# Issuing the experts' lower weights from ScalarE's queue, behind the eviction of the lower result

**Trace summary.** One profiled execution on the slowest core, in us unless ns is written; L12 is line 12 of the kernel. 1 busy time (PEld: TensorE's weight loads), 2 busy tenths in 40 slices (PEclk: granted clock), 3 DMA queues, 4 the chain that ended last, 5 costly groups with the idle time before them and its releaser, 6 DMA issues.

```text
span 1419.9 us, 20623 instructions
## 1 busy us (share of the span) xinstructions
PE 1329.0 (94%) x8397; PEld 655.9 (46%) x8398; DVE 494.0 (35%) x1061; ACT 187.2 (13%) x400; POOL 112.6 (8%) x159
## 2 busy tenths in 40 slices
PE   7999889999999899999999999999999999999996
PEld 6887776777688433333333333333333333233332
DVE  3554647444541513323222232223222322223223
ACT  3221112323310300000000000000000000000002
POOL 3002123330000000000000000000000000000000
PEclk9999999999999999999999999999999999999999
DMA  7433238183769899999999999999999999999993
GB/s 206 129 94 91 65 74 281 61 311 123 223 238 365 350 414 430 430 429 431 431 432 430 431 431 431 431 429 431 431 431 431 431 431 431 431 431 430 432 431 157
DMA packets 88212, 479.95 MB, mean 338 GB/s; under 512 B 13796, under 2 KB 54102, under 8 KB 63192
## 3 DMA queue, kind: packets, MB, share of 16 engines
q1 hardware_dynamic: 78808, 452.00, 78.3%
q0 software_dynamic: 7600, 25.45, 5.0%
q10 hardware_dynamic: 1744, 1.63, 0.4%
HBM read 478.60 MB, written 8.56 MB: 343 GB/s over the span
## 4 chain that ended last, share of the span: by engine, by line
PE 33%; DMA 31%; issue 1%; DVE 1%; ACT 0%; SPq 0%; DVEq 0%; POOL 0%; POOLq 0%; ACTq 0%
DMA ring<-in_w_up 30%; PE bank L2523 19%; PE bank L2544 8%; PE bank L2494 3%; PE bank L2536 1%; PE bank L2506 1%; PE bank L2476 1%; DMA ex_work<-scratch_h,ex_si 1%; PE bank L2482 0%; DVE x L2365 0%; PE bank L2104 0%; DVE ring L2430 0%; ACT ring L2331 0%; PE bank L2095 0%; ACT ex_work L2296 0%
## 5 line engine op out<-in xcount | busy, mean ns | idle before, releaser
L2523 PE MATMUL bank<-ring,ex_work 128*64 128x512 f32 x2032 | 459.1, 602 | 24.0 <-DMA ring<-in_w_up 23.8
L2523 PEld LDWEIGHTS bank<-ring,ex_work 128*64 128x64 f32 x2032 | 140.8, 138 | 327.3 <-issue 283.8
L2544 PE MATMUL bank<-ring,ex_work 128*64 128x512 f32 x1024 | 230.2, 603 | 0.0
L2376 DVE TENSOR_SCALAR ex_work<-bank 128x512 f32<-128x512 f32 x32 | 22.1, 692 | 401.4 <-PE bank L2523 401.4
L2365 DVE TENSOR_TENSOR x<-bank,x 128x512 f32<-128x512 f32 (+1 forms) x192 | 117.2, 670 | 100.4 <-PE bank L2494 100.4
L2544 PEld LDWEIGHTS bank<-ring,ex_work 128*64 128x64 f32 x1024 | 71.5, 138 | 156.5 <-issue 154.9
L2494 PE MATMUL bank<-ex_work,ex_back 64*128 64x512 f32 x384 | 91.1, 606 | 1.5 <-ACT ex_work L2296 1.5
L2250 POOL DMA_INDIRECT ex_work<-scratch_h,ex_si x31 | 31.7, 1022 | 598.3 <-PE bank L2476 597.5
L611 PE MATMUL bank<-hT,w_group 128*128 128x264 f32 (+1 forms) x336 | 75.8, 386 | 0.0
L2290 ACT ACTIVATE ex_work<-ex_work 128x512 f32<-128x512 f32 x32 | 20.1, 629 | 381.3 <-DVE ex_work L2376 381.3
L611 PEld LDWEIGHTS bank<-hT,w_group 128*128 128x128 f32 (+1 forms) x336 | 62.2, 186 | 12.7 <-issue 0.7
(11 more groups left out here) (498 smaller groups left out, 1212.1 us busy)
## 6 DMA issues: line engine op xcount, KB each, us to landing
ring<-in_w_up SPq DMA_DIRECT2D x127, 2048.0 KB, 23.3
ring<-in_w_down SPq DMA_DIRECT2D x64, 2048.0 KB, 26.8
w_group<-in_w_in SPq DMA_DIRECT2D x12, 1024.0 KB, 5.3
w_cmp<-in_w_in SPq DMA_DIRECT2D x8, 1024.0 KB, 8.7
ring<-in_w_out SPq DMA_DIRECT2D x8, 512.0 KB, 7.0
out_win_s<-in_state_win_kv POOLq DMA_DIRECT2D x1, 4088.0 KB, 30.5
x<-in_x_prompt SPq DMA_DIRECT2D x4, 512.0 KB, 5.2
win_rows<-in_state_win_kv SPq DMA_DIRECT2D x4, 512.0 KB, 5.3
```

The costliest lines, as they stand in the source:

```text
L2523: mm = mmul(banks[n // 2][lo:lo + SLOTS, :], B["xT"][:, k % 4, SLOTS * (k // 4):SLOTS * (k // 4) + SLOTS], (ninth[:, k, :] if e_ninth and ...
L2544: mm = mmul(banks[4][SLOTS * n:SLOTS * n + SLOTS, :], B["hT"][:, k % 4, SLOTS * (k // 4):SLOTS * (k // 4) + SLOTS], slot_of(8 + 4 * half + ...
```

**Starting point.**

| what | before |
|---|---|
| median of 3 runs | 1419.23 us |
| time of the profiled execution | 1421.6 us |
| its span | 1419.9 us |
| PE busy | 1329.0 us (94%) |
| DVE, ACT, POOL busy | 494.0, 187.2, 112.6 us |
| moved by DMA | 479.95 MB, mean 338 GB/s |
| queue of the weights (q1) | 452.00 MB |
| chain that ended last | PE 33%, DMA 31%, of it ring<-in_w_up 30% |

**Computes.**

```python
def clamped_swiglu(u):
    glu = jnp.minimum(u[..., :D_FF], SWIGLU_LIMIT)
    lin = jnp.clip(u[..., D_FF:], -SWIGLU_LIMIT, SWIGLU_LIMIT)
    return glu * jax.nn.sigmoid(SWIGLU_ALPHA * glu) * (lin + 1.0)

def moe_ffn(h, w_router, b_router, w_up, b_up, w_down, b_down):
    ...
    def expert_chunk(args):
        xc, e = args
        return clamped_swiglu(xc @ w_up[e] + b_up[e]) @ w_down[e] + b_down[e]
    ys = lax.map(expert_chunk, (xs, chunk_e)).reshape(slots, D_MODEL)
    out = jax.ops.segment_sum(ys * slot_w[:, None], slot_tok, num_segments=n + 1)[:n]
    return out.reshape(shp)

    # around it
    x = x + moe_ffn(rms_norm(x, norm_ffn), ...)
    y = rms_norm(x, norm_final)
```

**Modification.** SyncE keeps only the upper weights. ScalarE issues down(e + 2), both halves, on its own queue right after it has evicted the lower result of expert e (`rows(e)`), so the load no longer stands behind up(e + 2) part 3. ScalarE's loops go over pairs of experts now, since the place depends on whether the expert is even. The waits for the places' last use are the same or stricter: both halves wait for the whole product with down(e).

```diff
--- before.py
+++ after.py
@@ -2191,26 +2191,12 @@
                                          a["w_up"][0][bass.ds(e, 1), 256 * q:256 * q + 256, :].rearrange("e (p c) n -> (e p) c n", c=2)
                                          ).then_inc(ring_in[2 * q], 16)
 
-                    def down(e, half, wait):
-                        for j in range(2):
-                            slot = 8 + 4 * half + 2 * j
-                            if wait and j < 1:
-                                sp.wait_ge(S["down_used"], 1 * (e - 2) + j + 1)
-                            elif wait:
-                                sp.wait_ge(S["down_done"], e - 1)
-                            sp.dma_start(pairs[slot // 2][:],
-                                         a["w_down"][0][bass.ds(e, 1), 512 * j:512 * j + 512, :].rearrange("e (p b c) n -> (e p) b (c n)", b=2, c=2)
-                                         ).then_inc(ring_in[slot], 16)
-
                     up(1, True, (1, 2, 3))
                     up(2, True, first_free=True)
-                    down(2, 0, True)
                     up(3, True)
-                    down(3, 1, True)
                     with sp.Fori(2, NEXP // 2) as pair:
                         for half in range(2):
                             up(2 * pair + half, True)
-                            down(2 * pair + half, half, True)
                     def further(c, e, first):
                         if not first:
                             sp.wait_ge(down_done, c)
@@ -2295,20 +2281,37 @@
                             act.wait_ge(S["comb"], 3 * e)
                         nc.scalar.activation(B["y"][:], banks[4][:], ACT.Copy).then_inc(S["y_ready"], 1)
 
+                    def lower_next(e, half):
+                        act.wait_ge(S["down_done"], e - 1)
+                        for j in range(2):
+                            slot = 8 + 4 * half + 2 * j
+                            act.dma_start(pairs[slot // 2][:],
+                                          a["w_down"][0][bass.ds(e, 1), 512 * j:512 * j + 512, :].rearrange("e (p b c) n -> (e p) b (c n)", b=2, c=2)
+                                          ).then_inc(ring_in[slot], 16)
+
                     sigmoid(0)
                     turned_h(0)
                     sigmoid(1)
                     rows(0, False)
-                    with act.Fori(2, LATE) as e:
-                        turned_h(e - 1)
-                        sigmoid(e)
-                        rows(e - 1, True)
+                    lower_next(2, 0)
+                    with act.Fori(1, LATE // 2) as pair:
+                        for half in range(2):
+                            turned_h(2 * pair + half - 1)
+                            sigmoid(2 * pair + half)
+                            rows(2 * pair + half - 1, True)
+                            lower_next(2 * pair + half + 1, 1 - half)
                     turned_h(LATE - 1)
                     rows(LATE - 1, True)
-                    with act.Fori(LATE, NEXP - 1) as e:
-                        sigmoid(e)
-                        turned_h(e)
-                        rows(e, True)
+                    lower_next(LATE + 1, 1)
+                    with act.Fori(LATE // 2, NEXP // 2 - 1) as pair:
+                        for half in range(2):
+                            sigmoid(2 * pair + half)
+                            turned_h(2 * pair + half)
+                            rows(2 * pair + half, True)
+                            lower_next(2 * pair + half + 2, half)
+                    sigmoid(NEXP - 2)
+                    turned_h(NEXP - 2)
+                    rows(NEXP - 2, True)
                     sigmoid(NEXP - 1)
                     turned_h(NEXP - 1)
                     nc.scalar.activation(root_in[:], ident[:, 0:1], ACT.Sqrt)
```

**Forecast.** The prediction took DMA to bound the expert stage. Part 3 of up(30) landing 15.8 us later, less the 1.04 us wait that goes away, made about +14.8 us: 1434 us, range 1422 to 1441.

**After the run.** Run time went up by 1.0%.

The changed kernel takes 1436.03 us (median of 4 runs, 1432.06 to 1437.55) against 1419.79 us for the kernel before beside it (4 runs, 1418.68 to 1420.62). The ratio is 1.0101, with a 95% interval of 1.0082 to 1.0121: slower by about 1%. The medians are 16.2 us apart; by the ratio the loss is 14 us, between 12 and 17. The profiled execution has a span of 1435.3 us, 15.4 us more than before.

What follows compares the result with a forecast made beforehand.

Steps and rivals of the forecast that it cites:

- Bound by DMA, so issuing earlier brings no byte sooner: Expert stage from 600 us: engines full at 430 to 431 GB/s, so an earlier load only changes the order of bytes.
- The new queue shares the engines: Before part 3 of up(30): at equal shares down(31) takes 6.1 of its 9.7 us ahead of that part.
- The landing of part 3 of the upper matrix of expert 30: Part 3 of up(30) lands at 1375.8 instead of 1360.0, 15.8 us later, with 23.1 us of loads remaining.
- TensorE is bound by its own work from there, and the wait of 1.04 us that it had before the last part of the last upper matrix goes away: After part 3 of up(30) lands, the 1.04 us wait at up(31) goes away, leaving about +14.8 us.
- An even pace, in which every expert takes 29.8 us and waits for its last upper part: Last experts: part 3 lands about 29.8 us apart, TensorE waits about 1 us, and 12.2 us of a period are left.
- The way to a faster kernel, that two queues move more than one: Over 800 us of weight loading, 3% more rate gives back 24 us against 15 lost: 1410 us; chance of faster 0.11.

**Why the prediction was right.**

**The main cause.** The DMA engines are full at about 430 GB/s from 600 us until the last weights are there, before and after the change, so the last byte comes at the same time; from 1380 to 1400 us 317 GB/s moved before and 322 after. The change only puts lower weights ahead of upper ones. In the kernel before, the two halves of the last lower matrix came after everything else and landed under the work that precedes their use, with little to spare: the last weights moved between 1396 and 1398 us, and the product that uses them began at 1397.5. Now the last quarter (part 3) of the upper matrix of expert 30 starts its matmuls at 1374.96 us instead of 1360.04, 14.9 us later, and the rest of the kernel hangs on it: the median went from 1419.79 to 1436.03 us. With all loads left on one queue, and only the lower matrix of expert 31 put ahead of its upper one, the kernel took 1431.55 us against 1420.47: 11 of the 16 us from one swapped pair. With the old order restored for experts 20 to 31, while the lower weights of the 18 before them stayed on ScalarE's queue, it took 1422.44 us against 1422.00, the same.

**Bound by DMA, so issuing earlier brings no byte sooner.** Right. The rate per slice is as before, and a lower half reached its place in 16.0 us instead of 26.8 without the stream's getting faster.

**The new queue shares the engines.** Right. Equal shares were assumed; while both queues were moving, ScalarE's had 51.7% of the 16 engines and SyncE's 47.9% for the lower matrix of expert 31 (1363.0 to 1374.9 us), and 57% and 46% for that of expert 30 (1346 to 1350 us). The Trainium skill says on its page "DMA: Bandwidth & Descriptors", section "Queues, rings and completion order", that each DMA engine goes round-robin between the queues that have work for it; the trace agrees. The same page, section "Issuing engines are not separate DMA queues", says that transfers begun by different engines run on the same 16 DMA engines and interleave, which these runs show at 430 GB/s with one queue or two.

**The landing of part 3 of the upper matrix of expert 30.** It was forecast at 1375.8 us and came at 1374.9, but that it came so close is partly luck. The sum had the last lower matrix issued 12.2 us before this landing and moving from then on, so that half of 12.2, 6.1 us of its traffic, went ahead. It was in fact issued 15.2 us before, at 1359.7, since TensorE had not waited at expert 29; its first packet came 3.3 us after the issue; and by the landing it had moved 2.62 MB, which at 431 GB/s is again 6.1 us. Two wrong times cancelled. Another pair nearly did: behind the landing 8.67 MB were left, 20.1 us and not 23.1, and the stream ended before 1398 us and not at 1398.9. With ScalarE's queue used, but each load from expert 17 on issued only behind the upper product of the expert before, the kernel took 1431.68 us against 1420.47, so the queue alone brings 11 of the 16 us and the earlier moment the rest.

**TensorE is bound by its own work from there, and the wait of 1.04 us that it had before the last part of the last upper matrix goes away.** Right: the 64 matmuls of the last upper product run in 13.91 us without a gap.

**An even pace, in which every expert takes 29.8 us and waits for its last upper part.** Wrong as a picture of the stage. In the changed kernel, from about 940 us on, TensorE runs two experts without any wait and then waits 2 to 4 us at the third. The time came out right since expert 30 is one of those that wait. Where the wait falls an expert earlier the tail differs, and the step failed when it was used again: with only the lower matrix of expert 31 put back on SyncE's queue, behind its upper one, 8.4 us of loss were expected and 13.3 measured at the median (1433.74 us), and the last wait was at expert 29, 14.1 us late, with none behind it.

**The clock was left out of the sum.** After the wait of 4.13 us before the last part of the upper matrix of expert 30 the granted clock stood at 0.50 (1.2 GHz), and 16 matmuls took 5.16 us instead of 3.65, 1.5 us more. The later start, less the wait that went away, plus the slower matmuls, is 14.9 - 1.04 + 1.5 = 15.4 us, which is the whole difference of the two spans, against 14.8 us forecast. The Trainium skill, "TensorE: Matmul & The Clock Gate", section "HAM oscillation — how this bites in real kernels", describes waits for DMA between groups of matmuls that let the clock fall so that the next group starts slow; the trace agrees, here and behind the other waits of 4.1 us and more, while behind the waits of about 1.2 us of the kernel before the 16 matmuls kept their 3.65 us.

**The way to a faster kernel, that two queues move more than one.** It didn't happen: 429 to 433 GB/s in nearly all slices of the stage.

**What to carry to other kernels.**

When the DMA engines are full, as here at 430 GB/s with one queue or two, an earlier issue or a second queue is only a change of order, and it should be asked which transfer is then last and how much work hangs behind it. In the last few rounds the transfers that are used last should come last: one swapped pair at the last expert cost 11 us. A delay of 10.6 us, of which the cause ended 12 experts before the end, was won back and cost nothing, as TensorE alone needs 27.9 us for an expert and the DMA stream 29.8. Here the lower weights could wait and the upper ones could not, and a queue of their own gave the lower ones half of the engines. A sum that comes out right should also be checked term by term in the trace: here two of its times were 3 us off and cancelled.

**What the runs showed of the hardware that was not expected.**

- The clock falls after single waits. Behind the waits of 4.1 us and more the 16 matmuls of a part took 5.1 to 6.3 us instead of 3.65, and behind one of 6.7 us 48 took 13.26 instead of 10.52. Waits of 1.6 to 3.5 us were followed by both, 3.65 us (a wait of 3.00 us in the changed kernel at 863.9 us) and 5.1 to 6.6 us (5.35 behind one of 3.09 us at 1285.2 us); those of about 1.2 us by 3.65 us. A slower part costs time only if no wait for weights follows it: behind the 48 slow matmuls TensorE still waited 1.19 us for the next part.
- Slow stretches also come without any wait for weights: in the kernel before and in the variants, single groups of 32 lower matmuls took 8.78 us instead of 7.09 (at 989.9 us of the kernel before with a mean granted clock of 0.81). With the lower weights of experts 20 to 31 back on SyncE's queue there are four of them, at 1028.4, 1113.8, 1199.1 and 1284.4 us, 85.3 us or three experts apart, and 1.7 us each. What sets them off was not tried.
- Steady waits turned into rare long ones: about 1.2 us at each of the last nine experts before, about 1.4 us at most experts with ScalarE's queue and the issue at the old moment, but 2 to 4 us at every third with the earlier issue (1018.7, 1107.6, 1196.6, 1285.2, 1375.0 us). Why it is every third stays open.
